# The place of the next block's normed rows among DVE's merges

**Profile.** One profiled execution on the slowest core, in us unless ns is written; L12 is line 12 of the kernel. 1 busy time (PEld: TensorE's weight loads), 2 busy tenths in 40 slices (PEclk: granted clock), 3 DMA queues, 4 the chain that ended last, 5 costly groups with the idle time before them and its releaser, 6 DMA issues.

```text
span 2777.3 us, 58159 instructions; the slowest of 8 cores (2730.3 to 2777.3 us)
## 1 busy us (share of the span) xinstructions
PE 2108.5 (76%) x19527; PEld 1714.6 (62%) x19585; DVE 1643.9 (59%) x3432; ACT 1346.3 (48%) x3176; POOL 157.2 (6%) x296
## 2 busy tenths in 40 slices
PE   4756454677577978877888788878887888878887
PEld 3545343555466767665766577656765676767666
DVE  2424464655546666677667675767657766666632
ACT  2334554445532665356534654466436652765231
POOL 1100000000000000000001000110001000100000
PEclk9877676788889999999999899989999999999999
DMA  9996899489976625684569545873678356825744
GB/s 182 210 220 159 176 178 232 125 196 220 159 183 222 227 91 190 221 283 129 183 203 312 187 143 173 283 256 102 199 255 276 107 188 227 279 96 183 233 143 174
DMA packets 147662, 541.98 MB, mean 195 GB/s; under 512 B 19200, under 2 KB 21456, under 8 KB 146496
## 3 DMA queue, kind: packets, MB, share of 16 engines
q1 hardware_dynamic: 117920, 413.11, 45.8%
q0 software_dynamic: 29456, 125.14, 21.8%
HBM read 541.78 MB, written 75.83 MB: 222 GB/s over the span
## 4 chain that ended last, share of the span: by engine, by line
PE 34%; DVE 19%; DMA 19%; ACT 13%; issue 12%; DVEq 1%; SPq 0%; ACTq 0%; POOL 0%; POOLq 0%
PE PS L461 16%; DMA wslot<-scr 6%; PE PS L2191 4%; PE PS L470 4%; DVE tmpA_p L1390 3%; DMA wslot<-w_in 2%; DMA scr<-wslot 2%; DMA WA_p<-cmv 2%; DVE hnT_p L443 2%; ACT xn_p L417 1%; DVE WA_p L1745 1%; PE PS L1666 1%; DMA mkp<-OG_p 1%; PE PS L1667 1%; ACT WA_p L1790 1%
## 5 line engine op out<-in xcount | busy, mean ns | idle before, releaser
L461 PE MATMUL PS<-hnT_p,wslot 128*128 128x256 bf16 x7424 | 939.4, 284 | 204.3 <-DMA wslot<-scr 61.5
L461 PEld LDWEIGHTS PS<-hnT_p,wslot 128*128 128x128 bf16 x7424 | 735.4, 102 | 350.1 <-issue 241.9
L1390 DVE SCALAR_TENSOR_TENSOR tmpA_p<-CIN_p,CF,tmpA_p 128x256 f32<-128x256 f32 x576 | 273.2, 483 | 199.7 <-ACT CIN_p L1325 157.3
L2316 DVE TENSOR_TENSOR FA_p<-tmpA_p,PS 128x256 bf16<-128x256 f32 x176 | 73.6, 418 | 174.1 <-PE PS L461 94.7
L2191 PE MATMUL PS<-wslot,FA_p 128*128 128x256 bf16 x1408 | 168.1, 273 | 8.4 <-DMA wslot<-scr 7.7
L1666 PE MATMUL PS<-WA_p,WB_p 128*128 128x128 bf16 (+1 forms) x512 | 104.9, 263 | 71.8 <-DVE WA_p L1745 28.1
L2191 PEld LDWEIGHTS PS<-wslot,FA_p 128*128 128x128 bf16 x1408 | 133.8, 98 | 25.8 <-issue 11.5
L470 PE MATMUL PS<-wslot,FA_p 128*128 128x256 bf16 x1024 | 122.0, 273 | 13.3 <-DVE FA_p L2043 9.7
L480 PE MATMUL PS<-still,CB 128*128 128x512 bf16 x370 | 102.7, 416 | 32.6 <-ACT CIN_p L1325 15.3
L1797 ACT ACTIVATE N_p<-PS 128x512 bf16<-128x512 f32 x96 | 57.1, 595 | 136.6 <-PE PS L1681 83.1
L1324 ACT ACTIVATE tmpA_p<-PS,CF 128x256 f32<-128x256 f32 x192 | 89.0, 464 | 62.6 <-PE PS L461 62.0
(11 more groups left out here) (444 smaller groups left out, 4312.4 us busy)
## 6 DMA issues: line engine op xcount, KB each, us to landing
wslot<-scr SPq DMA_DIRECT2D x652, 512.0 KB, 5.1
wslot<-w_in POOLq DMA_DIRECT2D x36, 512.0 KB, 15.1
scr<-wslot SPq DMA_DIRECT2D x36, 512.0 KB, 12.8
XF_p<-cmk POOLq DMA_DIRECT2D x32, 512.0 KB, 7.4
wslot<-scr SPq DMA_DIRECT2D x32, 384.0 KB, 5.7
XF_p<-xp POOLq DMA_DIRECT2D x8, 1024.0 KB, 6.8
yp<-XF_p POOLq DMA_DIRECT2D x8, 1024.0 KB, 7.5
WA_p<-cmv POOLq DMA_DIRECT2D x32, 256.0 KB, 6.6
```

The costliest lines, as they stand in the source:

```text
L461: ins = E.e.matmul(pb(b, ntok), lhsT=wv(t, k, ncols, j * 128, 128), rhs=src[:, k * ntok:(k + 1) * ntok], start=(k == 0), stop=(k == nk - 1))
L1390: E.e.scalar_tensor_tensor(out=CACC[r][:], in0=CIN[cc % 8][:, i:i + TB], scalar=cw[:, i * 24 + cc:i * 24 + cc + 1], in1=CACC[r][:], op0=AL ...
L2316: E.e.tensor_tensor(out=P.FA[:, c * P.tb:(c + 1) * P.tb], in0=P.tmpA[c % 4][:], in1=pb(K.bank(key), P.tb), op=ALU.mult).then_inc(*K.to("ff ...
```

**Timings so far.**

| what | value |
|---|---|
| time, median of 3 executions | 2767.6 us (2764.78 to 2775.21) |
| the profiled execution | 2778.86 us; span of its slowest core, 6: 2777.3 us |
| spans of the 8 cores | 2730.3 to 2777.3 us |
| busy, core 6: PE / DVE / ACT | 76% / 59% / 48% of the span |
| chain that ended last: PE / DVE / DMA / ACT / issue | 34% / 19% / 19% / 13% / 12% |
| PE idle ahead of products from ORg_p, released by L2090 | 25.9 us in 6 waits |
| PE idle ahead of L480, released by L2090 | 11.4 us in 1 wait |
| DVE idle ahead of L429 (scaling of the square sums), blocks 0, 1, 2, 6 | 0, 2.79, 2.44, 2.44 us |
| granted TensorE clock, core 6, 1140 to 1165, 1165 to 1180, 1180 to 1200 us | 1.00, 0.77, 1.00 |

**Task.**

```python
def rmsnorm(x, g):
    xf = x.astype(jnp.float32)
    return xf * lax.rsqrt(jnp.mean(xf * xf, axis=-1, keepdims=True) + EPS) * g

def mixer_block(h, ...):                                  # h = rmsnorm(x, norm_mix_g)
    proj = (h @ w_in).astype(f32)
    ...
    y_a = (jax.nn.silu(rg) * o_r) @ w_branch_a            # retention branch
    ...
    y_b = o_g.reshape(b, t, GDN_V) @ w_branch_b           # gated-DeltaNet branch
    merged = jax.nn.sigmoid(ga) * y_a + jax.nn.sigmoid(gb) * y_b
    return merged @ w_out, s_ret_new, s_gdn_new, conv_new
```

**Patch.** The call that makes the next block's normed rows on DVE moves from in front of the branch stage into it, behind the first four merges of branch a.

```diff
@@ dve_branches
                     for T, who in both:
                         dve_merge_a(E, T, (who, "br", c), c)
                     yield
+                if c0 == 0 and blk < LAST:
+                    dve_norm_rows(E, P, (blk + 1, "in"), xt_pre)
                 for c in range(c0, c0 + n):
                     for T, who in both:
                         dve_merge_b(E, T, (who, "br", c), c)
@@ dve_all
                 mixers(E, blk, dve_ret, dve_setup, dve_chain, dve_rec, dve_gn, dve_rn, post, dve_snorm, no_qsq)
-                if blk < LAST:
-                    dve_norm_rows(E, P, (blk + 1, "in"), xt_pre)
                 merge(dve_branches(E, P, blk, Q if blk == S_NORM else None))
```

**Outcome.** Change in run time: -0.45%.

The kernel with the change takes 0.9955 of the time of the kernel before, 95% interval 0.9936 to 0.9974. That is 0.45% or, on 2767.6 us, 12.5 us less: faster beyond the uncertainty, but just inside half a per cent. The medians of all 22 executions, 2777.88 us before and 2807.7 us after, hold some in which one die (cores 0 to 3, or 4 to 7) was granted a lower clock and the time was longer; the ratio leaves such executions out on both sides, and those that it keeps took 2753.26 to 2768.31 us after the change.

The account below looks back on a forecast made before the run. The prediction took DVE's own sequence as the path in the branch stage. 15.0 us in blocks 2 to 6 and 4.5 in block 1 made 19.5, less 3 given back: 2751 us, 8 times in 10 between 2742 and 2762 us.

Parts of the forecast that it names:

- Merges fit the idle gap and the norm rows come no later: DVE between blocks: four merges of 1.41 us fit whole into the first idle gap, 2.44 us, without delaying the norm rows.
- 3.0 us a block in blocks 2 to 6: Branch stage: gain from DVE's shorter sequence, not PE's 5.08 us wait, as b merges then set the pace; 15.0 us together.
- The part for the moved merges: Blocks 2 to 6, behind the norm rows: DVE has 1.41 us less to do.
- The part for DVE's gaps on PE's products: Second half of the stage: PE, released some 4 us earlier, has products ready; gaps of 0.44, 0.71 and 0.45 us go.
- 4.5 us in block 1: Block 1, also carrying the sample rows: PE waits 11.38 us, b products start some 5 us earlier; 4.5 us gained.
- Nothing in block 0: Block 0: DVE reaches the norm rows with no gap in front and PE does not wait, so no gain.
- 3 us given back by later waits for weights: Stage behind the branches: rope and convolution start earlier, but later weight waits, one of some 6 us, take back 3 us.
- The sum: Whole kernel: gains of 19.5 us, 0.7%, with 3 us given back, making 2751 us likeliest.
- The way to the slower side: Weight waits and TensorE clock leave nothing, rows come 1.41 us later in seven blocks: 2777 us; slower by over 0.5%: 0.03.

**Why the time moved as it did, and why the prediction was off.**

**The cause.** Ahead of the next block's norm rows DVE stood idle for 2.44 us, until ACT had squared the rows. The change puts four merges, 1.41 us together, whose operands were long there, into that gap. Behind the norm rows DVE has that much less to do, and it finds the second half's products ready, as PE started them 4.7 us earlier (10.4 us into the stage instead of 15.1, core 6, block 2). The branch stage, from the first product of branch a to the end of the norm columns, falls from 27.9 to 25.3 us in blocks 2 to 6 and from 35.9 to 30.5 us in block 1: 18.5 us in sum. How the 2.6 us a block divide was shown by putting 1.42 us of filler on DVE behind the norm rows with the merges left early: PE was released as early (0.37 us of wait), and the stage grew by 1.5 us in the mean. So the larger part is DVE's work moved into the gap. The 1.0 us that was left of the gain is the worth of PE's earlier release, far less than the 5.1 us of its wait.

**What was given back.** PE gained more than DVE. In block 2 of core 6 it was through with its products 18.8 us after the stage's start instead of 25.0, DVE with the norm columns after 25.2 instead of 28.5. The difference of 2.9 us became a new wait of PE ahead of the projection. In the 4 us behind it the granted clock was 0.57 in the mean, and 0.50 (the level of 1.2 GHz) in the middle of them; 12 matmuls took 2.67 us instead of 1.47. The Trainium skill, TensorE: Matmul & The Clock Gate, section "HAM oscillation — how this bites in real kernels", describes how waits for DMA between groups of matmuls put the array back to the lower clock. The trace agrees, for a wait on DVE, with 0.57 here against 1.00 once the wait was filled. Over the five blocks 6.8 us went. Of these, 4.4 us lie between the norm columns and the first rope matmul, and filling the wait with 12 more matmuls that do nothing brought them back. The other 2.4 us lie in the long stretches behind, whose sums are uncertain by about 2 us on each side, and were not traced to a cause.

**Point by point.**

- Merges fit the idle gap and the norm rows come no later: right. 1.12 us of the gap were left over.
- 3.0 us a block in blocks 2 to 6, in sum 15.0: somewhat too much, 13.1 were measured. The part for the moved merges, 1.41 us, was right (1.42 us of filler with its 0.17 us of semaphore cost 1.5 us in the mean). The part for DVE's gaps on PE's products was put at 1.60 us, and 1.2 us are left for it of the mean gain of 2.6 us. The 3.0 us came from one block of one core, core 6, whose stage of 28.5 us was longer than the mean of 28.0 in its block and of 27.9 over the five. The stages before the change scatter from 27.0 to 28.6 us, and a sum taken from one of them has to allow for it.
- 4.5 us in block 1: 5.4 were measured, and 5.3 with the move in block 1 alone. Nothing shows that any of it was lost behind the stage: block 1's stretch there is 246.4 us on both sides.
- Nothing in block 0: right, 21.1 us on both sides.
- 3 us given back by later waits for weights: the step that failed. 6.8 us were given back, 4.4 of them by PE's clock in a wait that the change itself opened, while PE's idle time on transfers went from 6.2 to only 6.7 us. The prediction had seen that PE gains 5 us where DVE gains 3, and used it to choose the smaller number; it did not ask where the other 2 us go. They go into a wait of 2.9 us, and PE's clock pays for it. The clock appeared in the prediction only as something that falls "elsewhere", in the case against it.
- The sum: 19.5 less 3.0 was forecast, 18.5 less 6.8 was measured by the stages. The ratio makes it 0.45% where 0.6% was forecast, on the other side of half a per cent. 0.9955 of 2767.6 us is 2755.1 us, inside the range of 2742 to 2762 us; the median of all executions after, 2807.7 us, lies outside it.
- The way to the slower side, that clock and weights take all of the gain and the norm rows come later, was right in naming the clock. Its size was wrong, 6.8 of 18.5 us, and the norm rows did not come later.

**What to carry to other kernels.**

Where one engine waits for a small result of another, look for work behind it in program order whose operands are already there, and put it into the gap; count the gain on the engine that sets the pace, not on the one with the longest wait. Then take the difference between the two gains and look for where it stands as a new wait: if that is on TensorE ahead of dense matmuls, it can cost again in clock, as it did here, and filler matmuls may buy that back. Where the cores of a chip differ by more than the effect, compare stage by stage over all cores and not the spans of the slowest one.

**What the runs showed of the hardware.**

In blocks 2 to 6 of the eight cores, TensorE waited 2.9 to 3.0 us ahead of the projection with the change alone. In 36 of these 40 cases the granted clock was below 1.00 in the 4 us behind the wait, which cost up to 1.2 us there (12 matmuls in 2.67 us instead of 1.47) and 0.9 us in the mean of all 40; in 4 it stayed at 1.00. One of the four is core 1, block 3, where the first rope matmul came 1.47 us after the norm columns as before, while the eight cores' mean in that block was 2.3 us. With the filler on DVE, where the wait on cores 4 to 7 was only 1.2 to 1.4 us in 18 of 20 cases, the clock stayed at 1.00 in 17 of the 18. Further, the arrival at a fixed place of the program some 520 us in differed by up to 26 us between the cores of one execution (516.4 to 542.6 us), and which cores were late changed from one execution to the next: this scatter is twice the whole effect of the change.
